# State matmuls interleaved with projections, and the feed-forward part's first-norm scaling and residual rows moved

### Which function is being tuned?

```python
def trunk_layer(x, ...):
    q, k, v, u = jnp.split(x @ w_in, ...)
    a = attn(q, k, v)                              # window of 128, with sinks
    s = s5_mixer(u, h0, ...)                       # complex diagonal state, scan over positions, GELU, GLU
    mix = jnp.concatenate([a, s], -1) @ w_out
    h = layer_norm(DN_ALPHA * x + mix, ln1_g, ln1_b)
    g, up = jnp.split(h @ w_gate_up, 2, axis=-1)
    f = (jax.nn.silu(g) * up) @ w_down
    return layer_norm(DN_ALPHA * h + f, ln2_g, ln2_b)
```

### What was edited?

The projections and state matmuls of strips 5 to 7 are issued in another order: after the second of four channel tiles of states come the last attention transposes and one query projection, after the third another, after the fourth the rest. In the feed-forward part the scaling of gamma (G1) and beta (B1) by alpha moves from before the first SiLU to the ninth column tile of the first pass. A residual row tile past the fourth is normed, scaled and shifted after the next row tile than before.

```diff
@@ -817,11 +817,17 @@
                     states(s, (0,))
                     if s + 1 < NSTRIP:
                         transposes("x", s + 1, (3,))
-                    states(s, (1, 2, 3))
-                    if s + 1 < NSTRIP:
+                        states(s, (1,))
                         attn_tr(s, 3)
                         kv_out(s + 1, kvo_first(s + 1))
-                        proj(s + 1, Q_GROUPS + KV_GROUPS)
+                        proj(s + 1, Q_GROUPS[:1])
+                        states(s, (2,))
+                        proj(s + 1, Q_GROUPS[1:2])
+                        states(s, (3,))
+                        proj(s + 1, Q_GROUPS[2:] + KV_GROUPS)
+                    else:
+                        states(s, (1, 2, 3))
+                    if s + 1 < NSTRIP:
                         kv_out(s + 1, kvo_last(s + 1))
                         proj(s + 1, U_GROUPS[:1])
                     else:
@@ -1809,9 +1815,6 @@
                     act.activation(out=r1q[m][:], in_=r1q[m][:], func=AF.Identity, scale=rstd1[:, n:n + 1],
                                    bias=nmr1[:, n:n + 1]).then_inc(r_a, 1)
 
-                act.wait_ge(cg, 64)
-                act.mul(out=G1[:], in_=G1[:], mul=ALPHA)
-                act.mul(out=B1[:], in_=B1[:], mul=ALPHA).then_inc(a_g, 1)
                 for p in range(NP):
                     for j in range(NJ):
                         for c, (c0, cn) in enumerate(CH):
@@ -1821,6 +1824,10 @@
                                 act.wait_ge(am, u - 1)
                             act.activation(out=sgq[u % 2][:, 0:cn], in_=gu_bank(u, 0)[:, 0:cn],
                                            func=AF.Silu).then_inc(si, 1)
+                        if p == 0 and j == 8:
+                            act.wait_ge(cg, 64)
+                            act.mul(out=G1[:], in_=G1[:], mul=ALPHA)
+                            act.mul(out=B1[:], in_=B1[:], mul=ALPHA).then_inc(a_g, 1)
                         if 14 <= j < 18:
                             r_apply(p * NTT + j - 14)
                     for n in range(p * NTT, (p + 1) * NTT):
@@ -1829,8 +1836,8 @@
                             act.wait_ge(l_nm, n + 1)
                             act.activation(out=z2[m][:], in_=z2[m][:], func=AF.Identity, scale=rstd[m][:, 0:1],
                                            bias=nmr[m][:, 0:1]).then_inc(l_ap, 1)
-                        if n + 4 < (p + 1) * NTT:
-                            r_apply(n + 4)
+                        if p * NTT < n and n + 3 < (p + 1) * NTT:
+                            r_apply(n + 3)
 
             @block.vector
             def _(dv):
@@ -1898,8 +1905,8 @@
                         ln2(t0 + n)
                         if n >= 1 and t0 + n < LAST:
                             y_add(t0 + n - 1)
-                        if n + 4 < NTT:
-                            r_mul(t0 + n + 4)
+                        if n >= 1 and n + 3 < NTT:
+                            r_mul(t0 + n + 3)
                     if p + 1 < NP:
                         y_add(t0 + NTT - 1)
                     else:
@@ -1941,8 +1948,8 @@
                         if n >= 2:
                             pl.wait_ge(y_o[m], 16 * (n // 2))
                         pl.tensor_tensor(out=yo[m][:], in0=z2[m][:], in1=G2[:], op=ALU.mult).then_inc(y_m, 1)
-                        if n + 4 < t0 + NTT:
-                            r_add(n + 4)
+                        if t0 < n and n + 3 < t0 + NTT:
+                            r_add(n + 3)
 
 
 def head_order():
```

### What does the profiler show before the change?

The page is one execution under the profiler, slowest core; times in us unless marked ns, Lnnn a source line. Parts: engine busy times, 40 slices in busy tenths (PEclk is TensorE's granted clock), DMA queues, the critical chain, the costliest instruction groups (busy, mean ns, idle before and its releaser), DMA issues.

```text
span 1099.4 us, 22584 instructions; the slowest of 8 cores (1086.6 to 1099.4 us)
## 1 busy us (share of the span) xinstructions
PE 933.8 (85%) x8708; PEld 529.1 (48%) x8708; DVE 529.3 (48%) x930; ACT 372.7 (34%) x561; POOL 297.4 (27%) x259
## 2 busy tenths in 40 slices
PE   1588888789889888776639999899999989999986
PEld 0255554435445446444325565345556435655532
DVE  6999784656756747453212232442223343223254
ACT  5654435344465464443221231212122112113110
POOL 2278230430520510502001023421104322013142
PEclk9887787998998998895969999999999999999998
DMA  8945425633514223049158995208865414865011
GB/s 209 234 112 77 97 41 121 112 78 114 118 36 137 85 97 107 2 140 191 57 148 194 227 193 83 77 39 194 170 100 87 93 48 124 162 98 96 21 58 77
DMA packets 47352, 122.46 MB, mean 111 GB/s; under 512 B 8400, under 2 KB 20432, under 8 KB 47248
## 3 DMA queue, kind: packets, MB, share of 16 engines
q0 software_dynamic: 16592, 45.91, 26.8%
q1 hardware_dynamic: 30656, 75.10, 21.7%
HBM read 142.84 MB, written 30.10 MB: 157 GB/s over the span
## 4 chain that ended last, share of the span: by engine, by line
PE 66%; DVE 17%; issue 7%; ACT 3%; DMA 3%; POOL 2%; DVEq 1%; SPq 0%; POOLq 0%; ACTq 0%
PE BIG L1788 19%; PE d_down L1800 12%; PE ACC L1788 10%; PE ACC L734 6%; PE BIG L623 4%; PE ACC L545 3%; PE ACC L541 3%; DVE stats L1117 1%; PE ACC L705 1%; DVE M L1102 1%; DVE G L1284 1%; PE ACC L695 1%; DMA d_r1q<-z_sc 1%; PE ACC L736 1%; PE TP L523 1%
## 5 line engine op out<-in xcount | busy, mean ns | idle before, releaser
L1788 PE MATMUL BIG<-d_hT,d_wgu 128*128 128x256 bf16 (+1 forms) x1376 | 232.4, 327 | 23.7 <-DVE d_actT L1890 23.7
L1788 PEld LDWEIGHTS BIG<-d_hT,d_wgu 128*128 128x128 bf16 x1376 | 135.2, 98 | 113.9 <-issue 24.4
L1800 PE MATMUL d_down<-d_wdn,d_actT 128*128 128x512 bf16 x792 | 175.3, 384 | 9.0 <-DVE d_z L1851 9.0
L1890 DVE TENSOR_TENSOR d_actT<-BIG,d_sgq 128x512 bf16<-128x512 f32 (+1 forms) x88 | 49.0, 558 | 185.9 <-PE BIG L1788 156.8
L1800 PEld LDWEIGHTS d_down<-d_wdn,d_actT 128*128 128x128 bf16 x792 | 78.2, 99 | 105.0 <-issue 14.8
L1788 PE MATMUL ACC<-d_hT,d_wgu 128*128 128x256 bf16 (+1 forms) x688 | 118.0, 325 | 0.5 <-DVE d_actT L1890 0.5
L1915 POOL DMA_DIRECT2D d_wgu<-w_gate_up x62 | 33.2, 535 | 272.0 <-PE BIG L1788 189.2
L1822 ACT ACTIVATE d_sgq<-BIG 128x512 bf16<-128x512 f32 (+1 forms) x88 | 43.0, 490 | 170.9 <-PE BIG L1788 163.3
L541 PE MATMUL ACC<-tT,w_inb 128*128 128x512 bf16 (+1 forms) x288 | 76.0, 425 | 16.1 <-ACT sg L983 5.5
L1788 PEld LDWEIGHTS ACC<-d_hT,d_wgu 128*128 128x128 bf16 x688 | 67.2, 98 | 44.8 <-issue 1.0
L523 PE MATMUL TP<-identb,xb 128*128 128x128 bf16 x416 | 35.7, 239 | 45.0 <-ACT xb L854 30.9
(11 more groups left out here) (199 smaller groups left out, 1349.9 us busy)
## 6 DMA issues: line engine op xcount, KB each, us to landing
d_wgu<-w_gate_up POOLq DMA_DIRECT2D x66, 512.0 KB, 7.7
z_sc<-xr SPq DMA_DIRECT2D x18, 512.0 KB, 4.4
d_r1q<-z_sc SPq DMA_DIRECT2D x18, 512.0 KB, 12.4
xt<-xprev SPq DMA_DIRECT2D x16, 512.0 KB, 17.9
xt<-xmain SPq DMA_DIRECT2D x16, 512.0 KB, 6.2
xr<-xmain SPq DMA_DIRECT2D x16, 512.0 KB, 10.6
y_main<-d_yo SPq DMA_DIRECT2D x16, 512.0 KB, 2.7
wdn_bf<-w_down POOLq DMA_DIRECT2D x11, 512.0 KB, 11.0
```

Source lines behind the costliest of these rows:

```text
L1788: ins = pe.matmul(gu_bank(u, g)[:, 0:cn], lhsT=wgu[b][:, kt, g * 128:(g + 1) * 128], rhs=hT[p % 2][:, kt, c0:c0 + cn], start=kt == 0, stop ...
L1800: ins = pe.matmul(dnb[h][:], lhsT=actT[:, j, n * 128:(n + 1) * 128], rhs=wdn[:, j, h * 512:(h + 1) * 512], start=j == 0, stop=j == NJ - 1)
L1890: dv.tensor_tensor(out=actT[:, j, c0:c0 + cn], in0=gu_bank(u, 1)[:, 0:cn], in1=sgq[u % 2][:, 0:cn], op=ALU.mult).then_inc(am, 1)
```

### How fast was the old version?

| | |
|---|---|
| time, three runs | 1117.91 us median (1102.24 to 1218.37) |
| profiled execution | 1100.94 us, span 1099.4 us |
| TensorE matmul busy | 933.8 us (85%) |
| VectorE / ScalarE / GpSimd busy | 529.3 / 372.7 / 297.4 us |
| chain that ended last | PE 66%, DVE 17%, issue 7%, ACT 3%, DMA 3% |

### What happened to the run time?

Change in run time: -1.4%.

The changed kernel is 1.41% faster: its time is 0.9859 of the time before, 95% interval 0.9829 to 0.9889. At about 1101 us that is 15.5 us: no change at all lies outside the interval, and the gain is under 2%. The profiled execution took 1085.16 us, its span is 1083.6 us. The plain medians (1127.84 us after, 1110.08 us before) hold executions in which cores of a die were granted a lower clock, and the ratio leaves those out.

A forecast was written before the change was run, and what follows sets the result against it. The prediction took a TensorE-to-VectorE chain to set the middle strips' end, and TensorE's waits to hold the feed-forward part. Cost 11.5 less gains 17.5 and 9 gave -15 us on about 1102: 1087 us, range 1072 to 1104.

The forecast's parts named there:

- a loss of 11.5 us in the strips: Strips 5 to 7: VectorE's later start costs about 3, 4.9 and 3.5 us, some 11.5 us in all.
- a gain of 17.5 at the start of the feed-forward part: Behind the barrier: with gamma and beta scaled later, TensorE resumes near 551 instead of 568.47, 17.5 us gained.
- a gain of 9 at its residual rows: Feed-forward part: residual rows taken up a tile later have landed, removing TensorE's three waits, about 9 us.
- That mechanism: Middle strips: VectorE rotates only after the last state matmul; work ahead delays it, and output matmuls wait, 4.9 us in the sixth.
- the one that was mis-sized: Seventh strip: half-width projections at 1.03 us a group and a key/value output of about as much, some 3.5 us lost.
- The step that was too small: Residual rows of the feed-forward part: three TensorE waits for a second row tile's sum vanish, about 9 us gained.
- The way in which it could have ended slower: First gate and up units wait for weights or bandwidth, and later strip loads add waits: near 1112 us; slower 0.05.

### Why was the prediction right?

The prediction was 1087 us (1072 to 1104): a loss of 11.5 us in the strips, a gain of 17.5 at the start of the feed-forward part, and a gain of 9 at its residual rows. The profiled execution took 1085.16 us, and the time fell by 1.41% (interval 1.11 to 1.71%), 15.5 us. The main cause of the gain is that the feed-forward part no longer waits for gamma and beta before its first SiLU: TensorE resumed 3.1 us after the barrier and not 18.9. The residual rows gave nearly as much, and the strips took a good part back: with the old order in the strips and the other two parts kept, the kernel was 2.6% faster than before.

- **The strips lose because VectorE starts later.** The prediction said that VectorE may rotate the states only after the last state matmul, that the transposes and two projections now stand ahead of it, and that TensorE would then wait: 4.9 us in the sixth strip, 3.5 in the seventh, 3 in the fifth. That mechanism held: the output matmuls' wait for the states went from 1.0 us to 13.3, and on all eight cores they now start 14.0 us after VectorE's rotation in each of the three strips. Measured from one strip's first state matmul to the next strip's (medians of eight cores), the fifth strip went from 79.5 to 83.2 us, the sixth from 75.8 to 80.9 and the seventh from 71.5 to 77.0: 3.7, 5.1 and 5.5, together 14.3. The rotation started 5.7, 5.1 and 5.0 us later; less the 1.3, 2.3 and 0 us by which the states had been ready early before, that gives 4.4, 2.8 and 5.0, so that some 2 us of the sixth strip's loss are not placed. The last stretch, from the eighth strip to the barrier, came out 2.0 us shorter (62.8 and 60.8) with its order unchanged, so that the front from the fifth strip on grew by 12.2. With the old order alone put back the kernel took 13.0 us less; with two projections between the state matmuls, not one, it took 7.6 us more, with no more changes from one kind of matmul to the other. The seventh strip is the one that was mis-sized. There the rotation starts 13.3 us after the first state matmul and not 8.3, 5.0 us later, not 3.5: the key/value output and the query projection between the state matmuls ran partly at the lower clock. The key/value output took 1.91 us there where it took 1.04 later in the strip, and the prediction had priced it at about 1. The trace of the kernel before already had it at 1.91 us right behind the state matmuls.

- **The start gains what ScalarE waited for.** The prediction was that the table load, the first SiLU and VectorE's product, 2.5 to 3 us, would be all that is left between the barrier and TensorE's next matmul, and that a wait for weights in its place was unlikely. It took 3.1 us. The gain is 15.8 us by the medians of the eight cores where 17.5 was forecast, which came from the slowest core (20.5 us before). With the scaling alone put back the kernel took 17.3 us more.

- **The residual rows gain the wait and more.** The prediction took 9 us, the sum of TensorE's three waits for the residual sum. These are gone, but the part behind the first gate matmul is 11.9 us shorter (0.8 of it goes with the earlier start), and with the rows alone put back the kernel took 14.9 us more. The step that was too small is this term: it left out the clock. Before the change 11 of the 24 waits of the eight cores, each of about 3 us, were followed by some microseconds at the granted clock 0.50, in which the down projection runs at half its rate. With the rows alone put back 22 of 24 were, and the waits came to 9.1 to 12.7 us a core where they had been 8.1 to 9.0. Why the clock fell behind some waits and not behind others stays open. The prediction was also wrong in which row is held up: the third row tile's sum, not the second's. What it waits for is the sixth row tile, whose load stands behind the store of the first tile's output on SyncE.

The Trainium skill ("TensorE: Matmul & The Clock Gate", section "What's actually happening") says that the array's clock is gated to half when the engine has been idle and comes back once it is busy. The trace agrees where the clock fell (core 2, first pass: 1.00 before the wait, 0.50 behind it, 1.00 again within 6 us of the restart); behind the other 13 waits of the kernel before it stayed at 1.00.

That the sum came so near is partly luck. One gain was put too large (17.5 for 15.8), the other too small (9 for 11.9), and the loss in the strips too small (11.5 for 14.3 in the three strips, of which a shorter last stretch hid 2.0); these errors cancelled, and 15.5 us came out where 15 was forecast. The way in which it could have ended slower, that weights or bandwidth would hold the first units or that later loads would add to each strip, did not show: from the first gate matmul on, the kernel took no more time with the early start (518.2 us) than with the late one (519.0), and between the fifth strip and the barrier no engine of the slowest core waits for a transfer.

### What carries over to other kernels?

Where a second engine may start only after the last of a row of instructions, put other work behind that last one and not among them, unless the second engine's result has slack: here it had 1.3 and 2.3 us in two strips and none in the third, and the new order cost 12 us. A value that is needed late should be waited for late: one wait for a small table ahead of the first use of an in-order engine held up everything behind it, 15.8 us here. When a wait of TensorE goes away, look at the matmuls behind it too: they may have run at the lower clock, and then the gain is the wait and what they lose.

### What did the runs show of the hardware?

The granted clock also falls in stretches in which the profile shows TensorE busy throughout. In the seventh strip before the change, core 2 did state matmuls (32 rows, 64 columns each) and four transposes with no idle time from 413.86 to 422.03 us and was granted 0.54. In the sixth strip of the changed kernel, from the first state matmul to the last, three cores were granted 1.00 throughout and took 12.3 us; the other five were granted 0.76 to 0.87 and took 13.4 to 14.6. On one of these (core 1) the query projection right behind two groups of state matmuls took 3.62 us where the next took 1.90. Windows of the kernel before:

```profile
413.86:422.03 8.17, 8.17 (x261) 7.55 (x261) 3.22 (x11) 2.17 (x5) 0.69 (x1) 0.54 0.02 4
```

So the same program meets a different clock on different cores at the same place, and a stretch that was busy in the profile is no proof that the clock is up. What sets it apart was not tried.
